# First stage woven tile by tile, later weight requests held back, and the output weights requested after the last square

## The edit

It has three parts. The order of the first stage is rewritten: own tiles 4 to 7 and the halo tiles are transposed one at a time between the accumulations of groups 0 and 1, with their squares and the convolution's first six steps placed anew; the memory tiles are squared inside group 3, the scalings of the V weights follow later, and odd tiles are transposed into two further PSUM tensors (those of the memory scores). Behind the query groups the layer norm's pieces are moved two to four accumulations later, and the transposes of the memory output go behind the first gate accumulation. The requests for weight groups 2 to 5 each wait until group wi - 2 has finished its first accumulation. The requests for six of the `w_out` rows also wait for the last square.

```diff
@@ -313,6 +313,8 @@
             pam = [pT[i][:].rearrange("p a b -> p (a b)").bitcast(F32) for i in range(2)]
             pmo = [ps(p2, f"pmm_{10 + i}", [128, 512], F32) for i in range(4)]
             pSm = [ps(p2, f"pSm_{i}", [128, 512], F32) for i in range(2)]
+
+            pTt = [pT, [pSm[i][:].bitcast(BF16).rearrange("p (a b) -> p a b", b=128) for i in range(2)]]
             uflat = uext[:].rearrange("p c j t -> p (c j t)")
             d_xb = [sem(f"d_xb{i}") for i in range(4)]
             d_convw, d_wpw, d_grep, d_mg, d_ident = sem("d_convw"), sem("d_wpw"), sem("d_grep"), sem("d_mg"), sem("d_ident")
@@ -372,41 +374,51 @@
                         for qc in range(3 if kind in "ab" else 2):
                             put(kind, wi, ct, qc)
 
-            oslots += [("N", 0), ("N", 1), ("T", 0), ("N", 2), ("T", 1), ("N", 3), ("T", 2), ("N", 4), ("T", 3), ("N", 5), ("N", 6), ("N", 7)]
-            def put_qc(kind, wi, qc):
-                for t in range(2):
-                    put(kind, wi, t, qc)
-
-
-
-            put_qc("b", 0, 0)
-            put_qc("a", 1, 0)
-            oslots += [("T", 4), ("T", 5), ("T", 6), ("T", 7), ("N", 8), ("N", 9)]
-            put_qc("b", 0, 1)
-            put_qc("a", 1, 1)
+            oslots += [("N", 0), ("N", 1), ("T", 0), ("N", 2), ("N", 3), ("T", 1), ("T", 2), ("T", 3), ("N", 4), ("N", 5)]
+
+
+
+            put("b", 0, 0, 0)
+            oslots += [("T", 4), ("N", 6)]
+            put("b", 0, 1, 0)
+            oslots += [("T", 5), ("N", 7)]
+            put("a", 1, 0, 0)
+            oslots += [("T", 6)]
+            put("a", 1, 1, 0)
+            oslots += [("T", 7), ("N", 8)]
+            put("b", 0, 0, 1)
+            oslots += [("N", 9)]
+            put("b", 0, 1, 1)
+            put("a", 1, 0, 1)
+            oslots += [("T", 8)]
+            put("a", 1, 1, 1)
+            oslots += [("T", 9)]
             put("b", 2, 0, 0)
             put("b", 2, 0, 1)
-            oslots += [("T", 8), ("T", 9), ("N", 10), ("N", 11)]
-            put_qc("b", 0, 2)
-            put_qc("a", 1, 2)
+            for t in range(2):
+                put("b", 0, t, 2)
+            for t in range(2):
+                put("a", 1, t, 2)
             put("b", 2, 1, 0)
+            oslots += [("CV", 0, 6)]
             put("b", 2, 1, 1)
-            oslots += [("T", 10), ("T", 11), ("FV", 0)]
-            put_qc("b", 2, 2)
-            fv, fs = 1, 0
+            put("b", 2, 0, 2)
+            put("b", 2, 1, 2)
+            fv, fs = 0, 0
             for t in range(2):
                 for qc in range(3):
                     put("a", 3, t, qc)
-                    if qc != 1:
+                    if t == 0 and qc < 2:
+                        oslots.append(("N", 10 + qc))
+                    if t == 1:
                         oslots.append(("FV", fv))
                         fv += 1
+            oslots += [("T", 10), ("T", 11), ("CV", 22, 124)]
             for wi in range(4, 16):
                 kind = groups[wi][0]
                 n0 = len(oslots)
                 put_group(wi)
-                behind = {"mq": (1, 3), "fg": (2, 5, 7) if wi == 12 else (2, 5), "mg": (2, 5)}.get(kind, ())
-                if wi == 13:
-                    behind = (1, 3, 5, 7)
+                behind = {"mq": (0, 1, 2, 3), "fg": (1, 4, 7) if wi == 8 else (2, 5), "mg": (2, 5)}.get(kind, ())
                 tail = oslots[n0:]
                 del oslots[n0:]
                 for n, slot in enumerate(tail):
@@ -426,23 +438,24 @@
                 oslots.append(("MP", r))
                 if r % 2 == 1 and r < 15:
                     oslots.append(("MS", r // 2 + 1))
-                if r == 2:
+                if r == 4:
                     oslots.append(("LS",))
-                if r in (3, 5):
+                if r in (5, 7):
                     for qc in range(2):
-                        put("lm" if r == 3 else "lq", None, 0, qc)
-                if r in (7, 8):
-                    oslots.append(("SR", r - 7))
-                if r == 7:
+                        put("lm" if r == 5 else "lq", None, 0, qc)
+                if r in (9, 11):
+                    oslots.append(("SR", (r - 9) // 2))
+                if r == 8:
                     oslots.append(("RS",))
-                if 9 <= r < 13:
-                    oslots.append(("U", r - 9))
-                if r >= 8:
+                if r >= 12:
+                    oslots.append(("U", r - 12))
+                if r >= 10:
                     oslots.append(("FK", fk))
                     fk += 1
-            for j in range(NJ):
-                put("ymt", None, j, 0)
             for i in range(8):
+                if i == 1:
+                    for j in range(NJ):
+                        put("ymt", None, j, 0)
                 put("g", 20 + i // 4, i // 2 % 2, i % 2)
                 oslots.append(("FK", fk))
                 fk += 1
@@ -450,6 +463,10 @@
                     oslots.append(("US", i))
             for i in range(8):
                 put("pw", None, i // 2, i % 2)
+                if i in (3, 7):
+                    oslots.append(("FK", fk))
+                    fk += 1
+            assert fk == 16
 
             wbuf = [wi % 6 if wi < 18 else wi % 2 for wi in range(len(groups))]
             wold = [max([v for v in range(wi) if wbuf[v] == wbuf[wi]], default=None) for wi in range(len(groups))]
@@ -548,10 +565,14 @@
                 load_half(0, 0)
                 e.wait_ge(d_xb[3], 16)
                 load_half(0, 1)
-                for wi in range(1, 5):
+                load(1)
+                for wi in range(2, 6):
+
+                    e.wait_ge(s_omm, min(n for n, a in enumerate(accs) if a[1] == wi - 2) + 1)
+                    if wi == 5:
+                        e.wait_ge(s_h, 10)
                     load(wi)
-                e.wait_ge(s_h, 10)
-                for wi in range(5, 20):
+                for wi in range(6, 20):
                     load(wi)
                     if wi == 18:
                         e.wait_ge(s_omm, last_of[16])
@@ -571,17 +592,18 @@
                             e.wait_ge(d_ident, 16)
                         e.wait_ge(s_h, t + 1)
                         for half in range(2):
-                            if t > 0:
-                                e.wait_ge(*tr_evac(t - 1, half))
+                            if t > 1:
+                                e.wait_ge(*tr_evac(t - 2, half))
                             for kk in range(8):
                                 k = half * 8 + kk
-                                inst = e.transpose(out=pT[half][:, kk, :], in_=hb[t % 4][:, k * 128:(k + 1) * 128], identity=ident[:])
+                                inst = e.transpose(out=pTt[t % 2][half][:, kk, :], in_=hb[t % 4][:, k * 128:(k + 1) * 128], identity=ident[:])
                             inst.then_inc(s_tr, 1)
                     elif slot[0] == "MS":
                         a = slot[1]
                         qc, hh = a // 4, a % 4
                         if a == 0:
                             e.wait_ge(*nev("mv"))
+                            e.wait_ge(*tr_evac(11, 1))
                         for mt in range(2):
                             if a > 0:
                                 e.wait_ge(s_mex, 2 * (a - 1) + mt + 1)
@@ -596,7 +618,6 @@
                             e.wait_ge(s_ym, 2 * (r - 2) + 2)
                         else:
                             e.wait_ge(*tr_evac(10, 1))
-                            e.wait_ge(*tr_evac(11, 1))
                         for i in range(2):
                             jq = 2 * half + i
                             for mt in range(2):
@@ -680,7 +701,7 @@
                         if t % 2 == 0:
                             for half in range(2):
                                 e.wait_ge(s_tr, 2 * t + half + 1)
-                                e.copy(out=tile_dst(t, half), in_=pT[half][:]).then_inc(s_trA, 1)
+                                e.copy(out=tile_dst(t, half), in_=pTt[0][half][:]).then_inc(s_trA, 1)
                     elif slot[0] == "MS":
                         a = slot[1]
                         for mt in range(2):
@@ -692,8 +713,9 @@
                         square(e, slot[1])
                     elif slot[0] == "FV":
                         k = slot[1]
+                        if k in (0, 3, 7):
+                            e.wait_ge(s_h, {0: 9, 3: 10, 7: NTL}[k])
                         if k == 0:
-                            e.wait_ge(s_h, NTL)
                             e.wait_ge(d_gcol, 16)
                         e.wait_ge(d_xp[k % 3], 16 * (k // 3 + 1))
                         e.activation(out=wv[:, k, 0:1024], in_=xp[k % 3][:], func=AF.Copy, scale=g_col[:, k:k + 1]).then_inc(s_fdA, 1)
@@ -826,6 +848,18 @@
                             e.scalar_tensor_tensor(out=ymem[:, j, hh * 128:(hh + 1) * 128], in0=pam[r % 2][:, i * 129:i * 129 + 128],
```

(29 more changed lines are left out.)

## What the kernel has to compute

```python
h = rmsnorm(x, norm_g)                       # x (1, 8192, 2048) f32
cv_a, cv_b, cv_gate, fq, fk, fv, f_logit, fox_gate, mq, mem_gate = split(h @ w_in)
u = causal_depthwise_conv(cv_a * sigmoid(cv_b), conv_w, conv_b)      # 31 taps, 512 channels
y_conv = (silu(layernorm(u)) @ w_conv_pw) * silu(cv_gate)
logf = log_sigmoid(f_logit + b_f)                                    # 8 heads
y_fox = fox_attention(fq, fk, fv, logf) * silu(fox_gate)             # causal, 8 heads of 128
mk, mv = split(rmsnorm(mem, mem_norm_g) @ w_mem_kv)                  # 256 memory rows
y_mem = memory_attention(mq, mk, mv) * silu(mem_gate)                # 4 heads of 128
x = x + concat([y_conv, y_fox, y_mem]) @ w_out                       # w_out 2048 x 2048
return rmsnorm(x, final_g)
```

## Baseline

| | |
|---|---|
| median of 3 runs | 1690.27 us (1686.3 to 1693.95) |
| the profiled execution's own time | 1688.18 us |
| its span, slowest core | 1686.4 us |
| spans of the 8 cores | 1672.9 to 1686.4 us |
| busy, share of the span | PE 96%, PEld 58%, DVE 45%, ACT 55%, POOL 4% |
| chain that ended last | PE 87%, DMA 6%, ACT 3%, issue 2%, DVE 1% |
| DMA | 192.96 MB, mean 114 GB/s |

### Its profile

How to read it: one execution, slowest core, us unless ns; L and a number is a source line. 1 busy time by engine, 2 the same in 40 slices (tenths; PEclk the granted TensorE clock), 3 DMA queues, 4 the chain that set the end, 5 groups by cost and what they waited for, 6 DMA issues and landing times.

```text
span 1686.4 us, 32783 instructions; the slowest of 8 cores (1672.9 to 1686.4 us)
## 1 busy us (share of the span) xinstructions
PE 1614.8 (96%) x10830; PEld 975.8 (58%) x10968; DVE 755.6 (45%) x1815; ACT 932.4 (55%) x1860; POOL 64.4 (4%) x101
## 2 busy tenths in 40 slices
PE   2999999999999999999999999999999999899997
PEld 1454787445565656566666656565565665555443
DVE  4349998613343444344434433343343433244443
ACT  4441334462487867677777767665654654532332
POOL 1000100012000000000000000000000001001000
PEclk9978899999999999999999999999999999999999
DMA  9976893677423233324241515154162451908542
GB/s 248 241 144 130 166 189 107 125 200 176 97 98 57 95 50 109 63 89 72 86 103 49 124 34 139 32 138 93 59 144 43 121 118 50 189 2 186 177 140 91
DMA packets 51855, 192.96 MB, mean 114 GB/s; under 512 B 8048, under 2 KB 12784, under 8 KB 44144
## 3 DMA queue, kind: packets, MB, share of 16 engines
q0 software_dynamic: 13792, 65.54, 24.5%
q1 hardware_dynamic: 33456, 121.12, 22.2%
q10 hardware_dynamic: 4448, 4.19, 0.8%
HBM read 243.79 MB, written 12.58 MB: 152 GB/s over the span
## 4 chain that ended last, share of the span: by engine, by line
PE 87%; DMA 6%; ACT 3%; issue 2%; DVE 1%; another core or an unknown queue 0%; POOL 0%; DVEq 0%; ACTq 0%; SPq 0%; POOLq 0%
PE pm L1045 24%; PE pm L1031 23%; PE pmm L660 10%; PE pO L1079 8%; PE pS L1066 7%; PE pm L1097 6%; PE pmm L654 4%; DMA xp<-x_all 4%; DMA wv<-w_out 2%; PE pmm L663 1%; DMA xb<-x_own 1%; PE pmm L656 0%; PE pmm L658 0%; ACT P L1157 0%; ACT xp L262 0%
## 5 line engine op out<-in xcount | busy, mean ns | idle before, releaser
L1031 PE MATMUL pm<-wv,xT 128*128 128x384 bf16 (+1 forms) x3072 | 515.5, 309 | 0.3
L1045 PE MATMUL pm<-xT,wk 128*128 128x512 bf16 x1979 | 496.0, 380 | 3.7
L1154 ACT ACTIVATE P<-pS,bdg,rstd 128x128 bf16<-128x128 f32 x512 | 233.0, 456 | 287.1 <-PE pS L1066 190.4
L1031 PEld LDWEIGHTS pm<-wv,xT 128*128 128x128 bf16 x3072 | 285.6, 98 | 117.1 <-issue 0.2
L1045 PEld LDWEIGHTS pm<-xT,wk 128*128 128x128 bf16 x2048 | 185.0, 98 | 149.1 <-issue 1.4
L1157 ACT ACTIVATE P<-pS,bnd,rstd 128x384 bf16<-128x384 f32 (+2 forms) x448 | 264.2, 590 | 0.0
L1079 PEld LDWEIGHTS pO<-V,P 128*128 128x128 bf16 x2304 | 189.2, 98 | 122.4 <-issue 8.0
L1079 PE MATMUL pO<-V,P 128*128 128x129 bf16 x2304 | 256.9, 221 | 3.1 <-DVE P L1252 1.0
L1066 PE MATMUL pS<-qT,KT 128*128 128x384 bf16 (+3 forms) x732 | 236.7, 323 | 8.9 <-ACT P L1157 8.2
L1160 ACT ACTIVATE P<-pS,bnd,rstd 128x384 bf16<-128x384 f32 (+2 forms) x256 | 169.7, 671 | 91.3 <-PE pS L1066 76.5
L1191 DVE CAST KT<-pm 128x512 bf16<-128x512 f32 x128 | 88.4, 690 | 235.7 <-PE pm L1045 233.2
(11 more groups left out here) (135 smaller groups left out, 871.7 us busy)
## 6 DMA issues: line engine op xcount, KB each, us to landing
xp<-x_all SPq DMA_DIRECT2D x128, 512.0 KB, 4.6
xT<-x_t POOLq DMA_DIRECT2D x32, 1024.0 KB, 13.1
wb<-w_pack POOLq DMA_DIRECT2D x44, 512.0 KB, 12.1
xp<-w_in SPq DMA_DIRECT2D x32, 512.0 KB, 4.9
xb<-x_own SPq DMA_DIRECT2D x8, 1024.0 KB, 13.8
xo<-x_own SPq DMA_DIRECT2D x8, 1024.0 KB, 6.4
out<-obuf SPq DMA_DIRECT2D x16, 512.0 KB, 2.7
wv<-w_out POOLq DMA_DIRECT2D x8, 512.0 KB, 20.2
```

The costliest lines, as they stand in the source:

```text
L1031: inst = e.matmul(out=pm[gi % 2][:, 0:w], lhsT=x_[:, k, i * 128:(i + 1) * 128], rhs=wv[:, k, c0:c0 + w], start=(k == 0), stop=(k == 15))
L1045: inst = e.matmul(out=pm[gi % 2][:], lhsT=wk[:, k, h * 128:(h + 1) * 128], rhs=x_[:, k, :], start=(k == 0), stop=(k == 15))
L1154: inst = e.activation(out=P[t % NPB][:, 0:128], in_=pS[t % 2][:, 0:128], func=AF.Exp, bias=bdg[c % 2][:, kt, h:h + 1], scale=r_)
```

## Measured

Change in run time: -1.2%.

The changed kernel took 1669.01 us (median of 4 runs, 1667.25 to 1670.0) against 1689.05 us of the kernel before (4 runs). The ratio is 0.988, with a 95% interval of 0.9857 to 0.9902: 20 us or 1.2% faster. Run once more beside the kernel before it took 1670.08 us, ratio 0.9885 (0.9861 to 0.9909).

What follows compares the result with a forecast made beforehand. The prediction took TensorE, busy for 96% of the span, to set the time nearly everywhere. It summed 11 + 5 = 16 us, less 3 us for the clock: 1690.3 - 13 = 1677 us, range 1668 to 1688 us.

Steps and rivals of the forecast that it cites:

- The late requests: Late in the span, requesting six w_out rows behind the last square takes back 5 us of ScalarE's and TensorE's waits.
- The clock: At the 0.81 clock seen from 140 to 160 us, TensorE with fewer pauses may be held longer; 3 us subtracted.
- The removed waits: First stage: about 11 us of TensorE's 16.3 us of waits for evacuations and the memory output are removed.
- I expect no new wait: Holding back weight groups 2 to 5 adds no wait, as their data has 20 us and more until used.

## Looking back

### Why the prediction was right, and where its sum was not

The forecast was 1677 us with a range of 1668 to 1688 us; the kernel took 1669.0 us, near the lower end. It became 20 us faster, and 13 us were forecast: 5 us from the late requests for rows of `w_out`, and 8 us from the first stage (11 us of removed waits less 3 us for the clock). The first part was right for the reason given. The second was not: 11.7 us came, but from causes that the sum had with the wrong sign or not at all, with a new loss against them. That the time still fell into the range is, for the first stage, luck.

The main cause, with the split read on the slowest core, whose span fell by 18.3 us: 6.6 us come behind the first stage, from requesting six rows of `w_out` only behind the last square, and 11.7 us in the first stage, from a TensorE that no longer meets a stretch of some 160 us at a granted clock of 0.81, and from VectorE's unbroken chain of 124 convolution steps, which starts at 88.7 instead of 114.3 us. The spans of single cores over all executions on record, sorted by clock, put a price on each:

| kernel | mean span of cores at a mean clock of 0.989 or more | of cores with the early stretch at 0.81 (mean clock 0.976 to 0.981) |
|---|---|---|
| before | 1676.4 us (39 cores) | 1681.6 us (78) |
| before, with the late `w_out` requests alone | 1669.7 us (14) | 1675.2 us (26) |
| the same, and the convolution started earlier | 1666.6 us (8) | 1674.9 us (28) |
| changed | 1661.7 us (68) | none |

From 1681.6 to 1661.7 us are 19.9 us: 5.2 us for the clock, 6.7 us for the late requests, 3.1 us for the earlier convolution at the full clock (0.3 us at the low one), and 4.9 us for the rest of the new order, net of its new wait. The last step was not split. So the earlier convolution pays only where the full clock is there. The first stage shows the same: with the convolution started 12 us earlier but the clock still at 0.81, it ended at 389.4 instead of 389.5 us; with the full clock but the convolution held back by 13 us, at 383.0 us; with both, at 377.7 us.

Point by point:

- **The late requests: right.** 5 us were counted back, since six rows of `w_out` were requested while the last pieces of x were still read, and ScalarE waited 13.5 us for x and TensorE 6.3 us for ScalarE. With this edit alone ScalarE waited 2.7 us. It took the kernel from 1688.6 to 1683.0 us and shortened everything behind the first stage from 1291.6 to 1285.0 us, exactly as the full change did. TensorE's work in the stretch from 1450 to 1500 us rose from 44.43 to 49.79 us.
- **The clock: wrong in sign.** The sum subtracted 3 us because "a TensorE with fewer pauses may be held there longer", at "19% more per us". Instead the early stretch, which six of eight cores had from 69 us on, vanished. The 19% is off too: a clock of 0.81 makes the same work 23% longer by 1/0.81, and 49 matmuls of 128x512 took 13.04 us there against 10.74 us at the full clock, 21% more. That is a large effect on TensorE, but cores that kept the full clock before ended the stage only 5.2 us earlier than the others (384.3 against 389.5 us): core 2 then waited 16.9 us for the first memory output, which stands behind the convolution on VectorE.
- **The chain of VectorE: missing.** The prediction took TensorE as what sets the time nearly everywhere, and priced removed pauses one by one. It never asked where the 124 steps of 1.3 us end. On the slowest core, at the low clock, the chain ends at 290.5 us, just in time for TensorE, so it doesn't show as a wait; on core 2 of the same execution it fills 43.5% of the chain of work that ended last from 80 to 420 us. In the changed kernel it is in time again, by an estimated 7 us, read from the two variants of the last point below: holding it back by 13 us cost 5.3 us at equal clock.
- **The removed waits: too large.** Some 8 us were to go of the 5.8, 3.4 and 3.2 us that TensorE waited for evacuations. Of these kinds 4.0 us remain, but TensorE's waits for the scaling of tiles behind the first grew from 3.7 to 8.7 us: over the first 110 us the waits behind the first transpose fell from 18.0 to 12.7 us, by 5.3. The 3.9 us for the memory output are gone, and 3.6 us around its transposes have come. No run removed these waits alone, and none left out the second pair of PSUM tensors, so what they are worth in the result stays open.
- **"I expect no new wait": wrong.** TensorE now waits 22.2 us, because ScalarE waits 34.2 us for gate buffers: each is copied out to DRAM before it is used again, and that copy takes up to 47.7 us to land. The held requests for weights are one cause: they leave the DMA engines 0.51 busy from 80 to 100 us, and then eight go out at once. With the requests made at once the wait was 10.6 us and the first stage ended 6.9 us earlier, on cores at the full clock. That TensorE reaches the gates some 30 us sooner than on the slowest core before, while the DMA engines are full from 120 to 220 us, fits as the other: a full-clock core before, 12 us later than the changed kernel, waited 9.0 us, and with the gates 14 us later (convolution held back) the 22.2 us became 11.6. With a third gate buffer the wait was 2.5 us and the stage ended 7.1 us earlier. In both cases the convolution was on most cores the last to end again, so about 7 us is what the new wait costs beyond that floor.

Why the early stretch of 0.81 stays away is narrowed, not settled. The changed kernel with its weight requests made at once kept the weaving of tiles and the second pair of PSUM tensors, and met none at 69 us on its eight traced cores; the kernel before with the earlier convolution, but the old order up to the halo tiles, met it on all eight. So it is the order of work in the first 70 us with its PSUM tensors, and not the requests or the convolution. The old order doesn't force it either: cores 2 and 3 of the trace before ran it at 1.00. What in that order does it (before, 16.5 us of matmuls at 39 us, four tiles of transposes with pauses, then a dense run; after, single accumulations between transposes with TensorE 0.80 busy from 40 to 60 us) wasn't tried.

### What to carry to other kernels

Look at cores other than the slowest. When two engines' paths end together, the slowest core's waits show only one of them, or neither; a core at another clock shows what the next floor is, and how much of a gain it will swallow.

Judge a transfer by what it shares a window with. Rows that were first used some 130 us later took 6.6 us from a stage they had nothing to do with; and holding back early loads is no gain where the DMA engines then idle and the backlog meets the next spill.

When a variant's median contradicts its trace, split by granted clock first: the third gate buffer and the requests made at once read 1688 and 1690 us, but on the cores that kept their clock they were 6.5 and 4.9 us better than the changed kernel in the mean span. Don't throw the median away either: the time is that of the slowest core, and in these two variants and the one with the convolution held back 13 of 14 executions had a pair at the low clock, against two of nine of the changed kernel. Why they meet it more often isn't shown.

### What the runs showed of the hardware

TensorE's granted clock has a value between its two levels of 1.2 and 2.4 GHz: 0.81 of full speed. It came over pairs of cores (0 and 1, 2 and 3, and so on), in the same execution in which the other pair of the die kept 1.00. In six stretches read microsecond by microsecond it lasted 159 to 163 us: 69 to 231 us on core 6 of the kernel before, 353 to 515 us on core 2 in the repeat of the changed kernel, 242 to 401 us on core 6 with the third gate buffer. It began some us after TensorE had gone on densely behind pauses: in that repeat TensorE did nothing from 343 to 344 us and was busy again, almost without a break, from 345 us; the clock was 0.50 (1.2 GHz) from 345 to 347 us, 1.00 (2.4 GHz) from 348 us, and 0.81 from 354 us. The same pause passed without it on the other three pairs. The page "TensorE: Matmul & The Clock Gate" of the Trainium skill, in "Seeing it yourself", describes a current limiter at 13/16 of full speed that takes a whole die and holds it while the load lasts. The value agrees (0.81); here, though, single pairs fell while their die's other pair did not, and the clock came back while TensorE was still 0.99 busy (19.77 of 20 us from 500 to 520 us in that repeat).

Where the low stretch falls decides its price. In the first stage, with VectorE's chain as a floor, it cost 5.2 us. Over the end of that stage and the first chunk it cost about 30 us: 1694.3 us on core 2 against 1663.3 us on core 0 of the same execution.

A spill of 512 KB landed in 3.2 us at best and in 47.7 us at worst, when the loads on two other queues kept the DMA engines at 1.02 to 1.04. The page "DMA: Bandwidth & Descriptors" of the Trainium skill, in "Queues, rings and completion order", says that each engine takes turns between the queues by packets. The trace can't show whose turn it was; from 140 to 260 us the spill's queue moved 2.10 MB in 4160 packets and the two others 8.48 MB in 2341 and 10.64 MB in 2932, and no run here changed the packets' size.

A request can hold its engine. With the third gate buffer ScalarE requested spills at 167, 185, 202 and 220 us, and the last request took 14.91 us of its time instead of some 0.4 us; the longest of the four landings was 54.8 us. What held it wasn't tried.
